# Hybrid decoder layer on 8 cores: two weight pieces and the later x behind w_ada in the queue, the sink as a column of negated scores, the mean taken off in place, new orders

### What is the reference?

```python
mod = silu(c) @ w_ada + b_ada                    # w_ada is 2048 x 6144
shift, scale, gate = split(mod, 3)
h = x * (1 + scale) + shift
q, k, v, g_attn, glu_a, glu_b, g_conv = split(h @ w_in)     # 1024,256,256,1024,1024,1024,1024
scores = q k / 8 + bias[distance]                # causal, 128 keys back
probs = softmax(concat([scores, sink]))[..., :-1]            # one sink logit per head
y_attn = (probs @ v) * silu(g_attn)
u = glu_a * sigmoid(glu_b)
u = causal_depthwise_conv(u, width 31) + conv_b              # 1024 channels
u = silu(layer_norm(u)) @ w_pw + b_pw                        # over channels
y_conv = u * silu(g_conv)
y = concat([y_attn, y_conv]) @ w_out
out = layer_norm(2**0.25 * x + gate * y)
```

### What was edited?

What it does:

- **Queue.** Of the three resident pieces only G0 stays between the w_ada pieces. G1 and K are loaded behind the last of the 16, ahead of the x of tg 1. FIRST shrinks from six units to the two of G0; G1's and K's units for tg 0 run after it, each after a wait for its piece.
- **h of tg 1** becomes rows of ACT's list ("H"), with the x's arrival in the planner.
- **Sink.** The bias tile gets a 161st column with the sink's logit, and everything is negated: bias, q's scale (-0.125), the first core's mask. MX is a minimum over 161 columns and gives the negated maximum itself; NM, DN and the sink's exponential go; E1 has scale -1, and its row sums hold the sink; RD takes them directly.
- **Mean.** TS writes over vT in place of tnorm, so it waits for no Z; TM reads vT, and is what waits for Z.
- **Orders.** SLABS is another order of the same pieces, CHAINS another, with groups 4 and 6 split in halves and 2 and 3 exchanged. The planner's E1 costs 1.5 for 1.7; VA, VB and VR are drawn forward by 0.5.

```diff
-SLABS = [("G", 0), ("G", 1), ("K", 0), ("Q", 0), ("M", 0), ("A", 1), ("G", 2), ("A", 0), ("Q", 1), ("M", 1),
-         ("G", 3), ("M", 2), ("G", 4), ("V", 0), ("M", 3), ("Q", 2), ("Q", 3), ("G", 5), ("G", 6), ("M", 4),
-         ("A", 2), ("M", 5), ("A", 3), ("M", 6), ("G", 7), ("C", 3), ("C", 2), ("C", 0), ("M", 7), ("C", 1)]
+SLABS = [("G", 0), ("G", 1), ("K", 0), ("Q", 0), ("G", 2), ("A", 1), ("M", 0), ("Q", 1), ("M", 1), ("G", 3),
+         ("V", 0), ("G", 4), ("A", 0), ("M", 2), ("Q", 2), ("G", 5), ("M", 3), ("Q", 3), ("M", 4), ("G", 6),
+         ("A", 2), ("M", 5), ("G", 7), ("A", 3), ("M", 6), ("C", 3), ("C", 2), ("C", 0), ("M", 7), ("C", 1)]
-CHAINS = [(0, 0), (1, 0), (0, 1), (1, 1), (2, 2), (4, 2), (3, 2), (6, 2), (5, 2), (7, 0), (7, 1)]
+CHAINS = [(0, 0), (1, 0), (0, 1), (1, 1), (3, 2), (2, 2), (4, 0), (4, 1), (6, 0), (7, 0), (5, 2), (7, 1), (6, 1)]
-FIRST = [("Ga", 0, 0), ("Gb", 0, 0), ("Ga", 1, 0), ("Gb", 1, 0), ("K", 0, 0, 0), ("K", 0, 1, 0)]
-SECOND = [("Gs", 0), ("Gs", 1), ("K", 0, 0, 2), ("K", 0, 1, 2)]
+FIRST = [("Ga", 0, 0), ("Gb", 0, 0)]
+SECOND = [("Gs", 0), ("Ga", 1, 0), ("Gb", 1, 0), ("Gs", 1), ("K", 0, 0, 0), ("K", 0, 1, 0), ("K", 0, 0, 2), ("K", 0, 1, 2)]
...
-                if p in (5, 6, 7):
-                    resident_load(p - 5)
+                if p == 5:
+                    resident_load(0)
                 ada_load(2 * p)
                 x_load(p)
             ada_load(15)
+            for i in range(1, NRES):
+                resident_load(i)
             for n in range(8, 16):
                 x_load(n)
...
-                while h_at[0] < KC and (row == h_before or n_row >= h_row or h_at[0] < 2 * n_row - 4):
-                    make_h(h_at[0], 1)
-                    h_at[0] += 1
-                if kind == "act":
+                if kind == "H":
+                    make_h(row[1], 1)
+                elif kind == "act":
...
-                    e.wait_ge(s_nm4, i + 1)
+                    e.wait_ge(s_mx, i + 1)
                     if i >= 2:
                         e.wait_ge(s_Pb, 4 * (i - 1))
+                        e.wait_ge(s_rden, i - 1)
                     for s in range(4):
-                        e.activation(out=P32[k][:, s, :], in_=psf[:, S_BANK + s * 256:S_BANK + s * 256 + KW], func=AF.Exp,
-                                     bias=nm[:, k, s:s + 1], accum_out=rs[:, k, s:s + 1]).then_inc(s_P32, 1)
-                    e.activation(out=es[:, k, :], in_=nm[:, k, :], func=AF.Exp, bias=cpk[:, C_SK + g:C_SK + g + 1]
-                                 ).then_inc(s_es, 1)
+                        e.activation(out=P32[k][:, s, :], in_=psf[:, S_BANK + s * 256:S_BANK + s * 256 + KS], func=AF.Exp,
+                                     scale=-1.0, bias=nm[:, k, s:s + 1], accum_out=rs[:, k, s:s + 1]).then_inc(s_P32, 1)
...
-                    e.tensor_reduce(out=mx[:, i % 2, :], in_=A(psf, S_BANK, [[256, 4], [1, KW]]), axis=AX.X, op=ALU.max
+                        e.wait_ge(s_P32, 4 * (i - 1))
+                    e.tensor_reduce(out=nm[:, i % 2, :], in_=A(psf, S_BANK, [[256, 4], [1, KS]]), axis=AX.X, op=ALU.min
                                     ).then_inc(s_mx, 1)
...
-                    e.reciprocal(out=rden[:, k, :], in_=den[:, k, :]).then_inc(s_rden, 1)
+                    e.reciprocal(out=rden[:, k, :], in_=rs[:, k, :]).then_inc(s_rden, 1)
...
-                    if n >= 2:
-                        e.wait_ge(s_z, n - 1)
-                    e.tensor_tensor(out=tnorm[n % 2][:, :], in0=vT[:, c, tg * 512:(tg + 1) * 512], in1=mu_sb[:, :],
-                                    op=ALU.subtract).then_inc(s_ts, 1)
+                    tsl = slice(tg * 512, (tg + 1) * 512)
+                    e.tensor_tensor(out=vT[:, c, tsl], in0=vT[:, c, tsl], in1=mu_sb[:, :], op=ALU.subtract
+                                    ).then_inc(s_ts, 1)
```

More of the change, by code:

```diff
@@ L32 @@
 KW = 160
+KS = KW + 1
 LB = 192
@@ L80, in stage_order @@
     order = dict(pe=[], act=[], dve=[], dma=[])
-    clock = dict(pe=0.0, act=0.0, dve=0.0, dma=X_US)
+    clock = dict(pe=0.0, act=0.0, dve=0.0, dma=4 * MB_US + 8 * X_US)
     units = FIRST + SECOND + BURST + THIRD + [u for s_ in SLABS[NRES:] for u in units_of(s_)]
-    g_units = [("Gb", 0, 0), ("Gb", 1, 0)] + [u for u in units[6:] if u[0] in ("Gb", "Gs")]
+    g_units = [u for u in units if u[0] in ("Gb", "Gs")]
     todo = dict(pe=[("pe", u) for u in units], act=[], dve=[])
@@ L87, in stage_order @@
     state = dict(table="silu")
+    for si in range(1, NRES):
+        fin[("slab", si)], where[("slab", si)] = 2 * MB_US * si - 1.5, "dma"
+    for p in range(8):
+        fin[("x", p)], where[("x", p)] = 2 * MB_US * (NRES - 1) + X_US * (p + 1), "dma"
     left = {si: len(units_of(s_)) for si, s_ in enumerate(SLABS)}
@@ L111, in needs @@
         if k == "pe":
-            return [("slab", slab_of[row[1]])] if slab_of[row[1]] >= NRES else []
+            if row[1] in BURST:
+                return [("H", 3 if row[1] == BURST[0] else 15)]
+            return [("slab", slab_of[row[1]])] if slab_of[row[1]] else []
+        if k == "H":
+            return [("x", row[1] // 2)]
         if k == "slab":
@@ L239, in stage_order @@
             [("LS", n) for n in range(16)], [("PW", n) for n in range(8, 16)], [("WO", n) for n in range(16)]],
-        act=[[("act", u) for u in units if u[0] not in ("Ga", "M")], c0_rows] +
+        act=[[("act", u) for u in units if u[0] not in ("Ga", "M")], [("H", kc) for kc in range(KC)], c0_rows] +
             [[(k, i) for i in range(32)] for k in ("E1", "E2", "EV")] +
@@ L244, in stage_order @@
         dve=[glu_rows, [("mred", n) for n in range(8)]] +
-            [[(k, i) for i in range(32)] for k in ("MX", "NM", "DN", "RD", "Y")] +
+            [[(k, i) for i in range(32)] for k in ("MX", "RD", "Y")] +
             [[(k, 0), (k, 1)] for k in ("VA", "VB", "VR")] + [[(k, n) for n in range(16)] for k in ("TS", "TM", "W", "EW")] +
@@ L444, in build @@
     last_unit = {si: max(unit[u] for u in units_of(s_)) for si, s_ in enumerate(SLABS)}
-    g_units = [("Gb", 0, 0), ("Gb", 1, 0)] + [u for u in list(unit)[6:] if u[0] in ("Gb", "Gs")]
+    g_units = [u for u in unit if u[0] in ("Gb", "Gs")]
     piece_no = {u: n for n, u in enumerate(g_units)}
@@ L460, in build @@
     wo_base = [4 * 512, 0, 2 * 512]
-    h_before = ("act", BURST[1])
-    h_row = order["act"].index(h_before)
     loads = order["dma"]
@@ L856, in _ @@
             e.wait_ge(s_zero, 3)
-            h_at = [0]
-            for n_row, row in enumerate(order["act"]):
+            for row in order["act"]:
                 kind = row[0]
-                while h_at[0] < KC and (row == h_before or n_row >= h_row or h_at[0] < 2 * n_row - 4):
-                    make_h(h_at[0], 1)
-                    h_at[0] += 1
-                if kind == "act":
+                if kind == "H":
+                    make_h(row[1], 1)
+                elif kind == "act":
                     u = row[1]
```

141 lines of the change are left out of this document (58 added, 83 removed).

### Where does the old version spend its time?

One profiled execution on the slowest core, in us unless ns is written; L12 is line 12 of the kernel. 1 busy time (PEld: TensorE's weight loads), 2 busy tenths in 40 slices (PEclk: granted clock), 3 DMA queues, 4 the chain that ended last, 5 costly groups with the idle time before them and its releaser, 6 DMA issues.

```text
span 729.2 us, 11558 instructions; the slowest of 8 cores (725.7 to 729.2 us)
## 1 busy us (share of the span) xinstructions
PE 552.1 (76%) x3817; PEld 286.9 (39%) x3874; DVE 501.9 (69%) x749; ACT 280.3 (38%) x673; POOL 60.1 (8%) x96
## 2 busy tenths in 40 slices
PE   0111104578999999999999999999970899999990
PEld 0111102234444445575555555554430344444440
DVE  4000001005999999999999899999999862776773
ACT  1111101117210226638778849896524421112111
POOL 5201102001000000000000000001110000000000
PEclk9999997769999999999999999999995899999995
DMA  8999999947863555635263277249799473334312
GB/s 137 187 185 195 183 186 188 195 155 141 149 113 61 93 93 93 105 55 95 52 116 60 46 123 126 55 83 160 140 90 124 100 231 116 116 116 174 116 58 115
DMA packets 22298, 89.78 MB, mean 123 GB/s; under 512 B 4288, under 2 KB 5472, under 8 KB 15712
## 3 DMA queue, kind: packets, MB, share of 16 engines
q0 software_dynamic: 13840, 76.58, 56.8%
q1 hardware_dynamic: 8400, 12.46, 5.9%
HBM read 139.00 MB, written 8.79 MB: 203 GB/s over the span
## 4 chain that ended last, share of the span: by engine, by line
PE 45%; DMA 19%; issue 18%; DVE 10%; ACT 6%; DVEq 0%; ACTq 0%; POOLq 0%; POOL 0%
PE psf L640 24%; DMA wb<-wada 19%; PE psf L833 14%; DVE vT L1059 5%; PE psf L747 2%; PE psf L653 2%; PE psf L768 1%; PE psf L781 1%; ACT Pb L923 1%; ACT P L911 1%; PE psf L756 1%; DVE mx L1067 1%; ACT hT L850 1%; PE psf L798 1%; ACT zT L962 1%
## 5 line engine op out<-in xcount | busy, mean ns | idle before, releaser
L1059 DVE SCALAR_TENSOR_TENSOR vT<-uT,cpk,vT 128x512 f32<-128x512 f32 (+1 forms) x330 | 305.9, 987 | 4.7 <-ACT vT L899 3.6
L640 PE MATMUL psf<-hT,wb 128*128 128x512 bf16 (+1 forms) x1307 | 257.5, 349 | 4.6 <-DVE uT L1034 1.8
L640 PEld LDWEIGHTS psf<-hT,wb 128*128 128x128 bf16 x1344 | 115.3, 97 | 131.9 <-issue 2.7
L640 PE MATMUL psf<-chl,wb 128*128 128x2 bf16 x768 | 23.4, 164 | 109.1 <-DMA wb<-wada 109.1
L1002 DVE COPY mtmp<-psf 128x2 f32<-128x2 f32 x16 | 2.6, 159 | 128.2 <-PE psf L640 128.2
L850 ACT ACTIVATE hT<-xst,modT,s1T 128x640 bf16<-128x640 f32 (+1 forms) x32 | 26.8, 870 | 127.2 <-DVE s1T L1007 79.2
L640 PEld LDWEIGHTS psf<-chl,wb 128*128 128x128 bf16 x768 | 22.4, 101 | 113.7 <-issue 112.7
L833 PE MATMUL psf<-woutb,yTa 128*128 128x512 bf16 x250 | 60.0, 379 | 2.1 <-DVE sgcT L1139 1.8
L833 PE MATMUL psf<-woutb,sgcT 128*128 128x512 bf16 x251 | 60.0, 379 | 0.3
L911 ACT ACTIVATE P<-psf,nm 128x160 f32<-128x160 f32 x128 | 48.6, 392 | 22.7 <-DVE nm L1076 22.6
L971 ACT ACTIVATE sq<-vT,nmean 128x2048 bf16<-128x2048 f32 x8 | 16.0, 2002 | 104.3 <-DVE nmean L1171 104.3
(11 more groups left out here) (105 smaller groups left out, 586.0 us busy)
## 6 DMA issues: line engine op xcount, KB each, us to landing
wb<-wada POOLq DMA_DIRECT2D x24, 1024.0 KB, 22.1
wb<-wslabs POOLq DMA_DIRECT2D x19, 1024.0 KB, 10.9
woutb<-wout POOLq DMA_DIRECT2D x16, 512.0 KB, 14.4
vT<-xs SPq DMA_DIRECT2D x8, 1024.0 KB, 7.2
out<-vT POOLq DMA_DIRECT2D x8, 1024.0 KB, 4.3
xst<-xT POOLq DMA_DIRECT2D x8, 640.0 KB, 25.7
xst<-xT POOLq DMA_DIRECT2D x8, 512.0 KB, 25.8
wres<-wslabs POOLq DMA_DIRECT2D x2, 1024.0 KB, 32.0
```

The costliest lines, as they stand in the source:

```text
L640: ins = e.matmul(out, lhsT=l, rhs=r, start=(i == 0), stop=(i == len(pairs) - 1))
L1059: e.scalar_tensor_tensor(out=acc[:, lo:lo + n], in0=ub[:, 2 + j + lo:2 + j + lo + n], scalar=cpk[:, C_CW + r * 31 + j:C_CW + r * 31 + j + ...
```

### How long did it take before?

| | us |
|---|---|
| median of three runs | 729.6 |
| the profiled execution | 730.74 |
| its span, first to last instruction, slowest core | 729.2 |
| spans of the eight cores | 725.7 to 729.2 |
| TensorE busy, share of the span | 76% |
| VectorE busy | 69% |
| ScalarE busy | 38% |
| mean granted TensorE clock of the cores | 0.946 to 0.954 |

### What was expected?

TensorE was taken to set the end, through the opening and a hole near 545 to 567 us. 729.2 - 5 (opening) - 25 (hole) - 1.8 (wait for W) + 5 (norm, w_out) + 2 (lists) = 704.4 span, given as 705; range 696.5 to 718.

### Faster or slower?

Run time went down by 2.6%.

The changed kernel takes 709.0 and 711.8 us in two runs, against 729.2 for the kernel before: ratio 0.974, 95% interval 0.9687 to 0.9793, or about 710 us. Two more runs, of 732.2 and 733.7 us, had a lower granted clock on two cores (0.92, the others 0.95 to 0.96) and are not compared. The forecast was 705, its range 696.5 to 718. The profiled execution took 708.97 us, its slowest core 707.4 from first to last instruction where the sum had 704.4. The eight cores are at 703.9 to 707.4.

The account below looks back on a forecast made before the run.

Parts of the forecast that it names:

- What bounds the kernel: Whole span: TensorE sets the end; an edit is worth what it takes from the opening or the hole at 545 to 567 us.
- The queue: Opening: two resident pieces moved behind w_ada, 5.7 us each, bring its last result 11.4 us forward; gain 5, 0 to 7.
- The estimate of 4.8 us for w_ada: Opening: by the skill's DMA rate the two moved pieces bring w_ada forward by 4.8 us in place of 11.4.
- DVE's head start: DVE's taps: the first tap comes at 147 us, for a head start of 24 us.
- the sink: DVE in the 32 iterations: dropping NM, DN and their waits saves 23.5 us, at worst the 12.4 of busy time.
- 2 for waits between new rows: The fixed lists: waits between their new rows cost 2 us more, against 6 us of such waits today.
- the slower rival: TensorE before TP: waits for ACT's scaled probabilities could come in all 32 iterations, 750 us at 1.4 us each; chance 0.05.
- The hole: Last unit to PW: closed or nearly, PW ready at 536, gain 25 us plus 1.8 of WO's wait for W.
- I take off 4 us: Norm of tg 0, last tap to PW: 23.4 us before, 4 us less with the mean taken off in place.
- What is late next: The end: w_out's last five pieces take about 16 us, stall 0 to 2; 5 us allowed for norm and w_out together.
- better than the sum: Rival, whole kernel: no stall at w_out, no new waits, opening gains 7, giving 696 us; chance 0.08.
- It does nothing: Rival: opening gains 0, w_out's landing replaces the hole, the lists lose the rest: 727 to 732 us; chance 0.02.

Follow-up runs that it names:

- experiment 1: The changed kernel with G1 and K loaded between the w_ada pieces again: 724.0 us, ratio 0.9924 to the kernel before.
- experiment 2: The changed kernel with the sink undone (NM, DN and the sink's exponential back, 160 columns): 716.1 us, ratio 0.9815 to the kernel before.
- experiment 3: The changed kernel with the mean undone, TS writing to tnorm again and waiting for Z: 715.9 us, ratio 0.9822 to the kernel before.
- experiment 4: The changed kernel with w_out laid out in memory as 16 blocks, one for each piece: ratio 0.9766 to the kernel before.
- experiment 5: The changed kernel with the second x tile and the last norm's two vectors held until the first WO step is done: ratio 0.9782 to the kernel before.
- experiment 9: The changed kernel with the last product's first three groups taken together, kc 0 to 10 first: 711.6 us, ratio 0.9758 to the kernel before.
- experiment 12: The changed kernel with SLABS and CHAINS in their orders from before: 713.6 us, ratio 0.9788 to the kernel before.
- experiment 8: The changed kernel with M 7, the last piece of the gate's weights, right behind M 6: 705.9 us, ratio 0.9677 to the kernel before.
- experiment 10: The changed kernel with the gate turned by TensorE and written as 16 rows of 512 bytes: 707.6 us, ratio 0.9702 to the kernel before.
- experiment 11: The changed kernel with the gate written as 16 rows and M 7 right behind M 6: 703.1 us, ratio 0.9648 to the kernel before.

### Why was the prediction right, and where it was not?

**What bounds the kernel**: right. The time was in the opening and in the hole, and both gave.

**The queue**: the mechanism was right, its term too small. w_ada gained 12.4 us between pieces 9 and 15 (11.4 in the working) and was 2.5 us earlier by piece 9 already. Of "5 with 0 to 7", 9.3 came on the slowest cores (7.8 in the mean), outside its bounds. The estimate of 4.8 us for w_ada, from the Trainium skill, "DMA: Bandwidth & Descriptors", section "Anatomy of one DMA", does not hold: 6.2 us a piece here, and 6.3 when the pieces were put back, decide against it. The low clock behind the wait for G1 cost 1.4 us of the 2.0 allowed: 18.3 us to BURST at 159.83, for 16.9.

**DVE's head start and the sink**: the first tap at 142.73 for 147. tg 0's last v is copied from 509.08 on, inside the 505 to 520. The last tap of all is at 535.8 and not 525, since the norm of tg 0 goes ahead of the last of tg 1; no wait of TensorE comes from it. Taken back alone, the sink costs DVE some 21 us, near the 23.5 and not the 12.4 of its busy time, so the waits counted too. Of that 13.3 us reach PW.

**The lists**: "2 for waits between new rows" had the wrong sign: such waits shrank instead of growing. From Q0 to the last unit the kernel is 5.0 us faster; of TensorE's 6 us of waits there 1.2 are left. TP waits 0.3 us, so the slower rival has nothing for it.

**The hole**: nearly closed. PW starts at 531.6 for 536, but 4.7 us behind the last unit, and the working had it ready by then. The term mis-sized here is the norm's "I take off 4 us": from the last copy of v to PW it is 22.5 us, for 23.4 before, and putting the mean back adds 1.3. The new orders do carry the closing: without them PW is at 545.

**What is late next**: the step that failed. I named w_out, and gave "a stall of 0 to 2" and "5 for norm and woutb together" from 16 us of landing. It was 36 to the use, a wait of 11.9, the silu's 4.7 and 2.7 of low clock. The 2.9 us a piece came from the opening, where no such writes run; with the writes left out the five pieces land in a median of 12.7 us. The gate's 4-byte writes, which SP issues 4 us ahead, weren't in the working. They stood in the trace of before, in the DMA issues, where they took 46.2 us to land:

```profile
gate_scratch<-gateT SPq DMA_DIRECT2D x1, 8.0 KB, 46.2
```

By the rule in the prediction's own last part (a wait for w_out over 5 us) this step is wrong. Its 14 us on one side and the 4 and 7 on the other (opening, lists) nearly cancel, and the total is 3 us off: that it came so near is luck. Without the writes the kernel is at 697, in the case called better than the sum. "It does nothing" had the right mechanism, w_out's landing in the place of the hole, at about half the size it needed.

### What carries over to other kernels?

Before closing a hole, list everything that lands inside it, each DMA with its issue, its landing and its packet count: what is free under the hole is next on the path. Time a load by how it runs beside what else is queued at that moment, above all beside anything that writes a few bytes at a time. And when an experiment that takes one wait away brings nothing, look for the second wait on the same cause before giving up the cause.

### What did the runs show of the hardware that was not expected?

- 8 KB written as 2048 pieces of 4 bytes took 10 to 48 us to land where they were issued near the end of the units (all cores of the kernel before, of the changed one and of experiments 1 to 5, 9 and 12), and 62 to 72 us where they were issued near 460 us (experiment 8). As 16 rows of 512 bytes they took 1.3 or 1.4 us at the one place and 3.6 to 5.7 at the other (experiments 10 and 11). While the pieces were under way little else moved: 2 GB/s on core 1 of the changed kernel from 524 to 532 us, with the five loads of w_out issued from 526.2 on, and 45 GB/s on core 0.
- How the writes end goes by pairs of neighbouring cores (0 and 1, 2 and 3, and so on). In every pair of all ten profiled executions with these writes, 40 pairs, the core that issued them first had them landed in less time. In the changed kernel cores 1, 3, 4 and 6 issued 1.9 to 3.6 us ahead of their neighbours and took 10 to 11 us, the neighbours 35 to 36. The Trainium skill, "DMA: Bandwidth & Descriptors", section "Bandwidth", says that two cores that load from one memory share its rate. No run here takes one core of a pair away, so whether that is the cause stays open.
- A single chain of taps ran at 0.84 us a tap (9 in 7.59 us), chains that take turns at 0.68 (33 in 22.53).
